# Stick-breaking attention steps worked off one score bank at a time, diagonal side first

**Trace summary.** The page is one execution under the profiler, slowest core; times in us unless marked ns, Lnnn a source line. Parts: engine busy times, 40 slices in busy tenths (PEclk is TensorE's granted clock), DMA queues, the critical chain, the costliest instruction groups (busy, mean ns, idle before and its releaser), DMA issues. The chain is left out here.

```text
span 2842.7 us, 49256 instructions
## 1 busy us (share of the span) xinstructions
PE 2702.0 (95%) x18940; PEld 2522.2 (89%) x18940; DVE 1387.8 (49%) x2041; ACT 932.5 (33%) x1425; POOL 1001.0 (35%) x583
## 2 busy tenths in 40 slices
PE   8989978899999999999999899788999999999998
PEld 7977646699999999999999777566999999999998
DVE  3157778754434333333552566866343333333345
ACT  4148766632111211112231466355221211111112
POOL 2136657622222222222221466475222232222221
PEclk9999989999999999999999999899999999999999
DMA  4123304410111111111111343243111111111111
GB/s 154 49 64 98 90 21 116 118 60 31 45 54 49 44 44 44 48 55 45 46 37 52 105 128 104 64 139 111 48 44 57 44 44 44 55 48 44 44 45 68
DMA packets 176335, 185.28 MB, mean 65 GB/s; under 512 B 30326, under 2 KB 165967, under 8 KB 175860
## 3 DMA queue, kind: packets, MB, share of 16 engines
q1 hardware_dynamic: 173580, 172.66, 19.5%
q10 hardware_dynamic: 2448, 9.44, 1.0%
q0 software_dynamic: 144, 1.05, 0.1%
HBM read 173.24 MB, written 10.04 MB: 64 GB/s over the span
## 5 line engine op out<-in xcount | busy, mean ns | idle before, releaser
L484 PE MATMUL psum<-x_hi,w_hi 128*128 128x344 f32 x2688 | 577.1, 323 | 9.0 <-POOL w_lo L535 7.6
L484 PE MATMUL psum<-x_lo,w_hi 128*128 128x344 f32 x2688 | 571.0, 321 | 0.0
L484 PE MATMUL psum<-x_hi,w_lo 128*128 128x344 f32 x2688 | 568.7, 320 | 0.0
L484 PEld LDWEIGHTS psum<-x_hi,w_hi 128*128 128x128 f32 x2688 | 450.7, 189 | 11.3 <-issue 9.7
L484 PEld LDWEIGHTS psum<-x_lo,w_hi 128*128 128x128 f32 x2688 | 455.3, 189 | 0.0
L484 PEld LDWEIGHTS psum<-x_hi,w_lo 128*128 128x128 f32 x2688 | 449.0, 188 | 0.0
L1128 POOL TENSOR_TENSOR act_lo<-gate,act_hi 128x1032 fp32r<-128x1032 f32 x44 | 106.3, 2415 | 705.0 <-ACT act_hi L1086 705.0
L938 POOL TENSOR_TENSOR w_lo<-raw,w_hi 128x2048 fp32r<-128x2048 f32 x44 | 203.4, 4623 | 418.3 <-ACT w_hi L934 418.3
L1141 DVE TENSOR_TENSOR xT<-psum,xT 128x1032 f32<-128x1032 f32 x168 | 206.9, 1232 | 261.4 <-PE psum L484 257.2
L2059 POOL TENSOR_SCALAR rows<-rows,stat 128x128 f32<-128x128 f32 (+7 forms) x128 | 219.4, 1724 | 146.6 <-DVE stat L1778 145.8
L1149 DVE TENSOR_TENSOR a_pad<-psum,rstd 128x1032 f32<-128x1032 f32 x44 | 54.2, 1233 | 384.5 <-PE psum L484 384.5
(11 more groups left out here) (252 smaller groups left out, 4179.6 us busy)
## 6 DMA issues: line engine op xcount, KB each, us to landing
kpage<-in_cache_k_dram SPq DMA_DIRECT2D x256, 128.0 KB, 2.0
vpage<-in_cache_v_dram SPq DMA_DIRECT2D x256, 128.0 KB, 2.0
raw<-in_ffn_w_a_dram SPq DMA_DIRECT2D x22, 1024.0 KB, 5.0
raw<-in_ffn_w_b_dram SPq DMA_DIRECT2D x22, 1024.0 KB, 5.0
raw<-in_ffn_w_down_dram SPq DMA_DIRECT2D x22, 1024.0 KB, 4.8
raw<-in_w_qkv_dram SPq DMA_DIRECT2D x10, 1024.0 KB, 5.0
ncum<-ncum_scratch ACTq DMA_DIRECT2D x16, 512.0 KB, 3.9
raw<-in_w_o_dram SPq DMA_DIRECT2D x6, 1024.0 KB, 5.1
```

Of the source, the lines that this page charges most:

```text
L484: last = nc.tensor.matmul(out[:, c, 0:NG], w[:, k, cols], r(k)[:, c * NG:(c + 1) * NG], start=(k == 0 and part == 0), stop=(k == kt - 1 an ...
```

**Starting point.**

- device time, median of 3 executions (lowest to highest): 2842.54 us (2842.41 to 2847.08)
- the profiled execution: its time, the span of its trace: 2844.47 us, 2842.7 us
- busy over the span: PE, PEld, DVE, ACT, POOL: 95%, 89%, 49%, 33%, 35%
- steps of layer 0, first half with cached keys: about 180 to 370 us
- steps of layer 0, second half with cached values: about 420 to 575 us
- stretch 195 to 370 us: value products of TensorE (18 to a pair of steps): 504, so 28 pairs, 6.2 us a pair
- stretch 420 to 570 us: the same: 520, so about 29 pairs, 5.2 us a pair
- granted TensorE clock over the whole program: 0.981 of full speed

**Reference program.**

```python
def stick_breaking_attention(q, k, v, q_off):
    ...
        z = jnp.einsum('bqngd,bsnd->bngqs', qg, k, preferred_element_type=jnp.float32) * scale
        past = key_pos[None, :] < pos[:, None]
        log_keep = jnp.where(past, jax.nn.log_sigmoid(-z), 0.0)
        log_between = lax.cumsum(log_keep, axis=z.ndim - 1, reverse=True) - log_keep
        w = jnp.where(past, jnp.exp(jax.nn.log_sigmoid(z) + log_between), 0.0)
        o = jnp.einsum('bngqs,bsnd->bqngd', w.astype(v.dtype), v)
```

**Modification.** Large steps of layer 0 are worked off in two pieces: first the upper bank (keys 512 and up, with the diagonal), then the lower bank (keys 0 to 511). Scores are made upper bank first, and each bank is signalled and released by itself; ScalarE does its two sigmoids for the upper bank and then for the lower; the scan is two scans, the second starting from the last value of the first; GpSimd's product with `keep` is two; the turn takes the upper group of blocks first. New semaphores (`..._up`) carry the upper pieces. Small steps and layer 1 stay as they are.

```diff
--- before.py
+++ after.py
@@ -1443,6 +1443,7 @@
             s_pick, s_ve, s_vg = sem(f"dc_pick_{l}"), sem(f"dc_sums_copied_{l}"), sem(f"dc_heads_{l}")
             s_vu, s_tail, s_out = sem(f"dc_used_{l}"), sem(f"dc_tail_{l}"), sem(f"dc_out_{l}")
             s_sig, s_diag = sem(f"at_sigmoid_{l}"), sem(f"at_diagonal_{l}")
+            s_z_up, s_mid_up, s_read_up, s_w_up = (sem(f"at_{n}_{l}") for n in ("scores_up", "mid_up", "scores_read_up", "weights_up"))
             if fox:
                 s_nc = [sem(f"at_ncum{j}_{l}") for j in range(2)]
                 s_neg, s_rc = sem(f"at_neg_max_{l}"), sem(f"at_recip_{l}")
@@ -1468,7 +1469,8 @@
 
             groups, of_step, of_unit, of_quad = [], {}, {}, {}
             for N in range(STEPS):
-                for j0 in range(0, ORDER[N % ST] + 1, 4):
+                starts = list(range(0, ORDER[N % ST] + 1, 4))
+                for j0 in starts if fox else starts[::-1]:
                     of_step.setdefault(N, []).append(len(groups))
                     groups.append((j0, "act" if sum(1 for g in groups if g[0] is not None) % 2 == 0 else "dve"))
                 for u in units_at(k_step, N):
@@ -1493,6 +1495,12 @@
 
             def keys_of(N):
                 return (block_of(N) + 1) * P
+
+            def two_banks(N):
+                return not fox and block_of(N) >= 4
+
+            def uppers(N):
+                return sum(1 for M in range(N + 1) if two_banks(M))
 
             def buffer_of(N):
                 return z_ps[block_of(N) // 4]
@@ -1560,14 +1568,22 @@
                             pe.wait_ge(s_q, h + 1 - first.HEADS)
                             if h % HG == 0 and h // HG >= first.GROUPS:
                                 pe.wait_ge(s_k, 2 * (h // HG + 1 - first.GROUPS))
-                        if N >= 2:
+                        if two_banks(N):
+                            if N >= 2:
+                                pe.wait_ge(s_read_up, uppers(N - 2))
+                        elif N >= 2:
                             pe.wait_ge(s_read, N - 1)
                         q = queries[h % 2][:, i * P:(i + 1) * P]
                         out = buffer_of(N)
-                        for c0, c1 in pieces(0, (i + 1) * P):
+                        columns = list(pieces(0, (i + 1) * P))
+                        for c0, c1 in columns if fox else columns[::-1]:
+                            if two_banks(N) and c0 == 0 and N >= 2:
+                                pe.wait_ge(s_read, N - 1)
                             for keys in (k_hi, k_lo):
                                 last = nc.tensor.matmul(out[:, c0:c1], q, keys[:, h // HG % 2, c0:c1],
                                                         start=(keys is k_hi), stop=(keys is k_lo))
+                            if two_banks(N) and c0 > 0:
+                                last.then_inc(s_z_up, 1)
                         if fox:
                             last = nc.tensor.matmul(out[:, i * P:(i + 1) * P], ident_q[:, :], mask_q[:, :], start=False, stop=True,
                                                     skip_group_check=True)
@@ -1578,8 +1594,11 @@
                             wait_copied(pe, g - TB)
 
                     def turn(N):
-                        pe.wait_ge(s_w, N + 1)
+                        if two_banks(N):
+                            pe.wait_ge(s_w_up, uppers(N))
                         for g in of_step[N]:
+                            if not two_banks(N) or groups[g][0] == 0:
+                                pe.wait_ge(s_w, N + 1)
                             bank_free(g)
                             j0, j1 = blocks_of(N, g)
                             for j in range(j0, j1):
@@ -1754,13 +1773,22 @@
 
                     def read_scores(N):
                         L = keys_of(N)
-                        dve.wait_ge(s_mid if not fox else s_z, N + 1)
                         if not fox:
                             if N >= PB:
                                 dve.wait_ge(s_w, N - PB + 1)
-                            nc.vector.tensor_tensor_scan(backwards(keep[N % PB], SEQ - L, SEQ), backwards(buffer_of(N), 0, L),
-                                                         skip[:, 0:L], 1.0, ALU.mult, ALU.max).then_inc(s_read, 1)
+                            b, first_key = 1.0, L
+                            if two_banks(N):
+                                dve.wait_ge(s_mid_up, uppers(N))
+                                nc.vector.tensor_tensor_scan(backwards(keep[N % PB], SEQ - L + 512, SEQ), backwards(buffer_of(N), 512, L),
+                                                             skip[:, 0:L - 512], 1.0, ALU.mult, ALU.max).then_inc(s_read_up, 1)
+                                dve.wait_ge(s_read_up, uppers(N))
+                                b, first_key = keep[N % PB][:, SEQ - L + 512:SEQ - L + 513], 512
+                            dve.wait_ge(s_mid, N + 1)
+                            nc.vector.tensor_tensor_scan(backwards(keep[N % PB], SEQ - L, SEQ - L + first_key),
+                                                         backwards(buffer_of(N), 0, first_key),
+                                                         skip[:, L - first_key:L], b, ALU.mult, ALU.max).then_inc(s_read, 1)
                             return
+                        dve.wait_ge(s_z, N + 1)
                         h = head_of(N)
                         if N % ST == 0:
                             dve.wait_ge(s_nc[h % 2], 16 * (h // 2 + 1))
@@ -1957,6 +1985,14 @@
                             return
                         if N >= ROWS:
                             act.wait_ge(s_t, of_step[N - ROWS][-1] + 1)
+                        if two_banks(N):
+                            act.wait_ge(s_z_up, uppers(N))
+                            nc.scalar.activation(rows[N % ROWS][:, 512:L], z[:, 512:L], ACT.Sigmoid).then_inc(s_sig, 1)
+                            nc.scalar.activation(z[:, 512:L], z[:, 512:L], ACT.Sigmoid, scale=-1.0).then_inc(s_mid_up, 1)
+                            act.wait_ge(s_z, N + 1)
+                            nc.scalar.activation(rows[N % ROWS][:, 0:512], z[:, 0:512], ACT.Sigmoid)
+                            nc.scalar.activation(z[:, 0:512], z[:, 0:512], ACT.Sigmoid, scale=-1.0).then_inc(s_mid, 1)
+                            return
                         act.wait_ge(s_z, N + 1)
                         nc.scalar.activation(rows[N % ROWS][:, 0:L], z, ACT.Sigmoid).then_inc(s_sig, 1)
                         nc.scalar.activation(z, z, ACT.Sigmoid, scale=-1.0).then_inc(s_mid, 1)
@@ -2065,9 +2101,15 @@
                             nc.gpsimd.tensor_tensor(rows[N % ROWS][:, L - P:L], rows[N % ROWS][:, L - P:L], tri_strict[:, :],
                                                     ALU.mult).then_inc(s_diag, 1)
                             pool.wait_ge(s_diag, N + 1)
+                            c1 = L
+                            if two_banks(N):
+                                c1 = 512
+                                pool.wait_ge(s_read_up, uppers(N))
+                                nc.gpsimd.tensor_tensor(rows[N % ROWS][:, c1:L], rows[N % ROWS][:, c1:L],
+                                                        keep[N % PB][:, SEQ - L + c1 + 1:SEQ + 1], ALU.mult).then_inc(s_w_up, 1)
                             pool.wait_ge(s_read, N + 1)
-                            nc.gpsimd.tensor_tensor(rows[N % ROWS][:, 0:L], rows[N % ROWS][:, 0:L],
-                                                    keep[N % PB][:, SEQ - L + 1:SEQ + 1], ALU.mult).then_inc(s_w, 1)
+                            nc.gpsimd.tensor_tensor(rows[N % ROWS][:, 0:c1], rows[N % ROWS][:, 0:c1],
+                                                    keep[N % PB][:, SEQ - L + 1:SEQ - L + c1 + 1], ALU.mult).then_inc(s_w, 1)
                         for h in queries_at(N):
                             pool.wait_ge(s_w, N + 1)
                             high_queries(h)
```

**After the run.** The edit hardly moved the run time (-0.44%).

The kernel after took 2831.86 us, the median of 6 executions (2827.98 to 2835.14), beside 2844.14 us for the kernel before on the same chips (2842.41 to 2847.19). The ratio is 0.9956, 95% interval 0.9945 to 0.9967: 12.3 us, or 0.4%, faster.

The account below looks back on a forecast made before the run. It took TensorE (24.2 of 25 us busy) as nearly full during cached keys, and held up by the scan during cached values. Terms -13, -2, +2 and +2 for added waits gave -11 us: 2831 us, range 2818 to 2843.

Parts of the forecast that it names:

- The first half of the steps, forecast 0: Layer 0, cached keys: little to win; -2 us for earlier turns, +2 for ScalarE's added time, mostly falling into its idle time.
- The second half of the steps, forecast 13 us: Layer 0, cached values: 10 of TensorE's 13.5 us before scores and 3 of 4.2 before the turn go away.
- ScalarE's 0.35 us more per large step: Sigmoids of a 1024-key step in layer 0: ScalarE pays 2.39 instead of 2.05 us, 28 times 0.34 (9.5 us).
- VectorE's was forecast at 0.15 us: Scans of a 1024-key step in layer 0: VectorE pays 2.44 instead of 2.29 us, plus a wait for its first scan.
- the 3 us taken off for the product: Layer 0, cached values: 3 of the 4.2 us TensorE stands before the turn for the product go away.
- The strongest way to the other side: Cached keys: ScalarE and TensorE's queue set the pace, added costs land in full, half the stalls go: about 2849 us; slower 0.12.
- the first step: Layer 0, cached keys: TensorE busy 24.2 of 25 us and ScalarE 20.3, so little to win; -2 and +2 us.
- 9.5 us of ScalarE: Large steps of layer 0: ScalarE's 28 times 0.34 us of added sigmoid time, landing in full in the slower case.
- 2 of waits: TensorE's queue, two more waits per large step: +2 us in all, landing in full in the slower case.
- half of the 13 us: Layer 0, cached values: only half of the stalls behind the -13 us go away in the slower case.

**Why the prediction was right in its sum and wrong in its parts.**

The forecast was 2831 us, 11 us less, and the kernel took 2831.86, 12.3 us less. The sum was close by luck: two wrong parts balanced. The halves below are cut by ScalarE's copy of the output of each of the 64 pairs of steps: pair 0 to 31, while the cached keys are worked in, and pair 36 to 63, with the cached values.

- **The first half of the steps, forecast 0, measured 9.0 us.** This is the step that failed. The prediction read TensorE's 24.2 busy us of 25 and ScalarE's 20.3, in one stretch of 25 us, as engines that are full through the whole half. They weren't: over the half TensorE was busy for 175.8 of 195.5 us before and 172.1 of 186.5 after. 5.2 of the 9.0 us were idle time that the trace shows, and 3.8 fell within busy time, for the same matmuls. Ends of matmuls are modelled, and so short gaps of TensorE are covered: its weight loads were busy only 130.7 of the 195.5 us. The Trainium skill ("Perfetto Trace Analysis", Identifying the Most-Contended Engine) says that matmul busy time isn't a good measure of how near TensorE is to its limit and that its headroom should be judged by the busy time of weight loads (or by the share of peak FLOPs); by that rule, the trace agrees.
- **The main cause.** VectorE works its queue in order. Before the change it stood for the second sigmoid over all keys and then scanned all keys, 2.2 us idle and 2.3 us of scan for 1024 keys in one place of the trace, and the short copies behind it waited. One of them, the copy of turned sample scores, frees the PSUM bank for the next cached keys, and TensorE's weight loads stood 9.1 us for it in the first half; after the change, 1.2 us. Moving only that copy to ScalarE in the kernel before, with no step split, brought 8.3 us in time and 7.9 us in the first half (counted from the first pair). With the copy moved in both kernels, the split brought 4.3 us instead of 12.3: about 8 of the 12.3 us run through this wait, and the cause of the other 4 stays open. The scans did not get cheaper (2.51 us for 2.29): they got out of the way earlier. The trace of the kernel before had this wait; the prediction looked only at the wait for the scan itself.
- **The clock took part, and the prediction had no term for it.** In pair 3 of the kernel before TensorE stood 1.42 us for that copy, the granted clock fell to 0.50 (1.2 of 2.4 GHz), and the pair took 8.38 us; another execution of the same steps stood as long, kept the full clock and took 6.87. The next pair won back 0.6 of the 1.5 us, so some 0.9 of the 9.0 us is such a drop.
- **The second half of the steps, forecast 13 us, measured 1.0**, in a part where single traces of the same work lie up to 3 us apart. The wait for the score banks did fall, from 13.5 to 3.5 us, and the one for the product from 4.2 to 1.8, so that part of the mechanism was right. What the prediction left out was what feeds this half: SyncE puts out one value page in 1.13 us, 128 of them in 144.3 us before and 143.7 after. TensorE's wait for pages grew from 4.5 to 9.1 us, and such waits cost more than their length: in one pair it stood 2.35 us, the granted clock fell to half, and the pair took 8.93 us; with page numbers that needn't be read it took 4.93. With such fixed page numbers the kernel after took 2819.89 us instead of 2831.86, while the kernel before gained only 1.5 us; in the second half it was 12.3 us ahead of the kernel before, 8.7 us more than the kernel before gained there from the same edit. That is what the stream of loads, with the clock drops behind its waits, took.
- **Between the halves 2.1 us were gained and not forecast.** No run isolates them.
- **Costs.** ScalarE's 0.35 us more per large step was forecast and came (2.4 for 2.04); VectorE's was forecast at 0.15 us and came at 0.22, as the second scan, which starts from a value in SBUF, took 1283 ns for 1224. No run isolates what they cost in time: with the order of the groups changed alone the kernel took 3 us more, and with scores, sigmoids and scans in pieces but the product whole it took 11 us less than before.
- **The product and the turn in pieces** were to give part of the 3 us taken off for the product. With both whole again the kernel took 2832.02 us, within the scatter of the full change; they gave nothing that can be measured.
- **The strongest way to the other side** (ScalarE and TensorE's queue in the first half are the limit, 2849 us) was wrong for the same reason as the first step: ScalarE's busy time in the first half rose from 156.1 to 158.3 us and the half got shorter. Its terms (9.5 us of ScalarE, 2 of waits, half of the 13 us) also add up to about 2847.5 us and not 2849.

**What to carry to other kernels.**

An instruction that waits in an in-order queue costs what stands behind it, not only its own time: look for short copies that free a buffer behind a long operation with an idle stretch ahead, and split the long one or move the short one to another queue. Before a stall is booked as gain, look at the fixed pace of what feeds the stretch (here 1.13 us a load in one queue, whose own waits were 1.8 us in 120): a stream with no slack takes back what the engines win. And a sum that comes out right is no proof of its terms, and a row of 25 us doesn't stand for a stage of 190. Only landmarks by stage showed that the gain lay in the other half.

**What the runs showed of the hardware.**

- Loads whose page number is read from the table went out at 1.13 us each, although one instruction of the DMA shows 0.34 us; with fixed numbers the queue had 62 us of slack in 121 us over the same count of loads (an estimate from these: under 0.5 us a load). The Trainium skill ("DMA: Bandwidth & Descriptors", Issuing engines are not separate DMA queues) calls the sequencer's time to start a DMA usually small beside the DMA. With fixed numbers the starts were no limit, as it has it; with the number read first, a load took 1.13 us of the queue beside 2.0 us from issue to landing and set the pace of a stage, and there the measurement decides.
- A wait of TensorE can be followed by half the clock. Behind a wait of 2.35 us for a page the granted clock fell from 1.00 to 0.50, and the pair of steps took 4.0 us longer than without the wait; behind one of 1.42 us it fell in one execution (8.38 us for the pair, 5.79 for the next) and stayed at 1.00 in another (6.87 and 6.40 us).
- GpSimd's product over the diagonal block (128x128) took 457 ns in the middle and up to 1449 ns. With VectorE's conversions, which read two operands from SBUF, cut to 64 columns the longest was 466 ns. The Trainium skill ("SBUF — State Buffer", Who interferes with whom) says that a VectorE instruction with two SBUF inputs contends with a GpSimd instruction that reads SBUF; by that rule, the trace agrees. The rows (min/median/max), kernel before and kernel before with short conversions:

```profile
L2065 POOL TENSOR_TENSOR rows<-rows,tri_strict x128: 450/457/1449, 176.5 to 563.9; 128x128 f32<-128x128 f32 x128
```

```profile
L2067 POOL TENSOR_TENSOR rows<-rows,tri_strict x128: 450/458/466, 176.9 to 558.3; 128x128 f32<-128x128 f32 x128
```
